# A Mamba-2 scan's decay rows as split products of 64 rows, and a SiLU moved ahead of a copy

### What is the reference?

```python
def step(state, inp):
    x_k, dt_k, B_k, C_k = inp
    acum = jnp.cumsum(dt_k * Ag, axis=1)
    seg = acum[:, :, None] - acum[:, None, :]
    decay = jnp.exp(jnp.where(causal[None, :, :, None, None], seg, -jnp.inf))
    xdt = x_k * dt_k[..., None]
    cb = jnp.einsum('blgn,bsgn->blsg', C_k, B_k)
    y_intra = jnp.einsum('blsgh,bsghp->blghp', cb[..., None] * decay, xdt)
    y_inter = jnp.einsum('blgn,bghpn->blghp', C_k, state) * jnp.exp(acum)[..., None]
    to_end = jnp.exp(acum[:, -1:] - acum)
    new_state = state * jnp.exp(acum[:, -1])[..., None, None] + jnp.einsum(
        'bsgn,bsghp->bghpn', B_k, xdt * to_end[..., None])
    return new_state, y_intra + y_inter
...
y = y.reshape(bsz, s, D_INNER) * jax.nn.silu(z)
```

### What was edited?

In place of one product for each head, each half of a step (four heads) has one product of 64 rows and 512 columns. For this the running sums are also formed turned over (heads on partitions, tokens along the free axis), twice, on partitions 0 to 31 and 32 to 63; VectorE copies them to SBUF; GpSimd rounds them, makes the remainder of the second copy, and spreads them over eight slots of 128 columns with a mask, so that only the head's own slot is not zero. A semaphore `rowD_ready` tells TensorE of it. On ScalarE `z_silu` now stands ahead of `state_copy`. The unused constant `fold` is replaced by two masks.

```diff
-CONSTS = [..., "fold", ...]
+CONSTS = [..., "headmask", "groupmask", ...]
-        "fold": (a % SLOTS) == np.arange(SLOTS)[None, :],
+        "headmask": (a % PER_GROUP) == np.arange(8)[None, :],
+        "groupmask": (a % SSM_HEADS) // 8 == np.arange(4)[None, :],
...
+        rowT, rowT_r = B.twin(TT, P)
+        _, split_r = B.twin(TT, P)
+        _, rowD = B.twin(TT, 8, P)
+        _, pick_r = B.twin(4)
...
                     act.activation(v, v, ACT.Exp).then_inc(dec_ready, 1)
+                if k in (2, 4, 6):
+                    z_silu(k // 2)
                 if 1 <= k <= 4:
                     state_copy(k - 1)
-                if k in (2, 4, 6):
-                    z_silu(k // 2)
...
+            pool.wait_ge(acum_ready, 1)
+            pool.tensor_copy(pick_r[0:64, :], C("groupmask")[0:64, :])
+            link(pool.tensor_copy(split_r[0:64, :, :], rowT[0:64, :, :]))
+            link(pool.tensor_tensor(split_r[32:64, :, :], rowT[32:64, :, :], split_r[32:64, :, :].bitcast(F32),
+                                    ALU.subtract))
+            for c in range(TT):
+                ins = pool.tensor_tensor(rowD[0:64, c, :, :], repeat(split_r[0:64, c, :].bitcast(F32), 8, 64),
+                                         over(C("headmask")[0:64, :], P, rows=64), ALU.mult)
+            ins.then_inc(rowD_ready, 1)
             for k in range(8):
...
             link(dve.tensor_copy(acum, cols(banks[5][:, 0:64], 2)))
+            dve.tensor_copy(rowT[0:64, :, :], cols(banks[5][0:64, 128:384], 2))
             dve.tensor_tensor(toend, banks[5][:, 64:96], acum[:, 0, :], ALU.subtract).then_inc(acum_ready, 1)
...
                         pe.matmul(b[:, 32 * c:32 * c + 32], C("tri_le"), dtA[:, c, :], start=True, stop=True)
+                    for c in range(TT):
+                        for r0 in (0, 32):
+                            pe.matmul(b[r0:r0 + 32, 128 + P * c:256 + P * c], dtA[:, c, :], C("tri_le"),
+                                      start=True, stop=True)
                     pe.matmul(b[:, 64:96], C("ones"), dtA[:, 0, :], start=True, stop=True).then_inc(cum_ps, 1)
...
             pe.wait_ge(cb_ready, 2)
+            pe.wait_ge(rowD_ready, 1)
...
                     if k >= 1:
                         pe.wait_ge(seg_ready, 2 * k - 1 + b)
-                    for i in range(4):
-                        h = 8 * g + 4 * b + i
-                        ins = pe.matmul(banks[2 + b][:, P * i:P * i + P], dtA[:, c, h:h + 1].to_broadcast([P, P]),
-                                        C("tri_le"), start=True, stop=True)
-                    ins.then_inc(rows_ps, 1)
+                    pe.matmul(banks[2 + b][:, :], pick_r[0:64, g:g + 1].to_broadcast([64, P]),
+                              rowD[0:64, c, 4 * b:4 * b + 4, :].rearrange("p a b -> p (a b)"),
+                              start=True, stop=True).then_inc(rows_ps, 1)
```

More of the change, by code:

```diff
@@ L101, in laid_out @@
             "xT": np.asarray(v["x"])[0].reshape(S, KT, P).transpose(2, 1, 0).reshape(P, KT * S)}
-CONSTS = ["ident", "tri_le", "tri_lt", "flip", "sufneg", "negones", "ones", "segmask", "strictmask", "fold", "iota", "iota_low", "passes", "neghalf"]
+CONSTS = ["ident", "tri_le", "tri_lt", "flip", "sufneg", "negones", "ones", "segmask", "strictmask", "headmask", "groupmask", "iota", "iota_low", "passes", "neghalf"]
 def constants():
@@ L198, in view, with over, repeat @@
                 return v
-        def over(ap, *dims):
+        def over(ap, *dims, rows=P):
             n = ap.shape[1]
-            return ap.unsqueeze(2).to_broadcast([P, n, dims[0]])
-        def repeat(ap, n):
-            return ap.unsqueeze(1).to_broadcast([P, n, ap.shape[1]])
+            return ap.unsqueeze(2).to_broadcast([rows, n, dims[0]])
+        def repeat(ap, n, rows=P):
+            return ap.unsqueeze(1).to_broadcast([rows, n, ap.shape[1]])
         def cols(ap, n):
@@ L338, in two_blocks @@
             "dt_ps", "dt_dve", "dt_act", "dtA_ready", "cum_ps"))
+        rowD_ready = sem("rowD_ready")
         acum_ready, decay_ready, conv_done, xc_ready, z_ready = map(sem, (
```

### What does the profiler show before the change?

The page is one execution under the profiler, slowest core; times in us unless marked ns, Lnnn a source line. Parts: engine busy times, 40 slices in busy tenths (PEclk is TensorE's granted clock), DMA queues, the critical chain, the costliest instruction groups (busy, mean ns, idle before and its releaser), DMA issues.

```text
span 874.3 us, 11806 instructions
## 1 busy us (share of the span) xinstructions
PE 779.7 (89%) x4786; PEld 595.2 (68%) x4786; DVE 429.1 (49%) x718; ACT 340.4 (39%) x511; POOL 100.8 (12%) x118
## 2 busy tenths in 40 slices
PE   3999998989997768758999899779998999898997
PEld 2887677765554324428999788668876887686875
DVE  4665354542211011056887555766649545465462
ACT  4663254210000000045557555425437445646331
POOL 0224010000000000010000366520000404000000
PEclk9999589999999889888999999869999999797999
DMA  9967405959999999990455322106553555111201
GB/s 340 354 233 277 185 1 208 424 228 422 421 404 420 421 421 421 406 372 22 177 193 198 140 97 97 49 0 211 187 192 121 176 187 190 49 48 49 91 6 48
DMA packets 60917, 185.47 MB, mean 212 GB/s; under 512 B 4672, under 2 KB 6976, under 8 KB 49600
## 3 DMA queue, kind: packets, MB, share of 16 engines
q1 hardware_dynamic: 60160, 183.36, 55.7%
q10 hardware_dynamic: 704, 1.36, 0.5%
HBM read 183.66 MB, written 1.05 MB: 211 GB/s over the span
## 4 chain that ended last, share of the span: by engine, by line
PE 68%; DMA 10%; DVE 9%; ACT 6%; POOL 3%; issue 2%; SPq 1%; ACTq 0%; DVEq 0%; POOLq 0%
PE bank L1577 10%; PE bank L1579 10%; PE bank L1578 10%; PE bank L1741 4%; DMA x_residual<-in_w_down 3%; DMA ring<-in_w_gate 3%; DMA arena<-in_w_down 3%; PE bank L1836 3%; PE bank L1715 3%; PE bank L1837 3%; PE bank L1838 3%; PE bank L1783 2%; DVE ring_r L1051 2%; PE bank L1643 2%; PE bank L1752 2%; PE bank L2004 2%
## 5 line engine op out<-in xcount | busy, mean ns | idle before, releaser
L1051 DVE TENSOR_TENSOR ring_r<-ring,ring_r 128x2048 fp32r<-128x2048 f32 x72 | 165.8, 2322 | 46.7 <-ACT ring_r L624 46.5
L1577 PE MATMUL bank<-ring_r 128*128 128x512 f32 x352 | 141.6, 402 | 19.7 <-DVE ring_r L1051 14.9
L624 ACT ACTIVATE ring_r<-ring 128x2048 fp32r<-128x2048 f32 x72 | 136.8, 1914 | 36.6 <-PE bank L1579 32.9
L1579 PE MATMUL bank<-ring_r,hT_r 128*128 128x512 f32 x352 | 138.3, 393 | 0.0
L1578 PE MATMUL bank<-ring_r 128*128 128x512 f32 x352 | 138.2, 393 | 0.0
L1577 PEld LDWEIGHTS bank<-ring_r 128*128 128x128 f32 x352 | 66.9, 190 | 34.4 <-DVE ring_r L1051 14.9
L1579 PEld LDWEIGHTS bank<-ring_r,hT_r 128*128 128x128 f32 x352 | 66.8, 190 | 14.5
L1578 PEld LDWEIGHTS bank<-ring_r 128*128 128x128 f32 x352 | 66.9, 190 | 13.6 <-issue 0.5
L1741 PE MATMUL bank<-ring,arena 128*32 128x256 f32 x640 | 65.7, 395 | 9.5 <-DMA ring<-in_w_gate 9.5
L1305 DVE TENSOR_TENSOR wr<-bank,wr 128x256 f32<-128x256 f32 x8 | 3.4, 425 | 132.5 <-ACT wr L746 132.5
L1741 PE MATMUL bank<-arena 128*32 128x256 f32 x384 | 54.0, 430 | 7.8 <-DMA arena<-in_w_gate 7.8
(11 more groups left out here) (280 smaller groups left out, 1392.5 us busy)
## 6 DMA issues: line engine op xcount, KB each, us to landing
ring<-in_w_up SPq DMA_DIRECT2D x28, 1024.0 KB, 24.0
arena<-in_w_gate SPq DMA_DIRECT2D x20, 1024.0 KB, 21.5
ring<-in_m_in SPq DMA_DIRECT2D x20, 1024.0 KB, 7.6
arena<-in_w_down SPq DMA_DIRECT2D x16, 1024.0 KB, 23.0
ring<-in_w_in SPq DMA_DIRECT2D x12, 1024.0 KB, 11.4
ring<-in_w_gate SPq DMA_DIRECT2D x12, 1024.0 KB, 15.4
ring<-in_m_out SPq DMA_DIRECT2D x8, 1024.0 KB, 5.2
ring<-in_ple_gate SPq DMA_DIRECT2D x8, 1024.0 KB, 5.1
```

Of the source, the lines that this page charges most:

```text
L624: act.activation(w_hi(h, of), ring[:, of.slot(of.split[h]), :], ACT.Copy).then_inc(w_hi_ready, 1)
L1051: dve.tensor_tensor(ring_r[:, slot, :], ring[:, slot, :], w_hi(h, of).bitcast(F32), ALU.subtract)\
L1577: pe.matmul(banks[bank0 + t][:, :], a, wh[:, k, :], start=kt == 0, stop=False)
L1579: ins = pe.matmul(banks[bank0 + t][:, :], b, wh[:, k, :], start=False, stop=kt == n_kt - 1)
```

### What were the times without the change?

| what | us |
|---|---|
| time, median of three runs | 876.62 |
| time of the profiled execution | 876.04 |
| its span | 874.3 |
| PE busy | 779.7 (89%) |
| PE weight loads busy | 595.2 (68%) |
| DVE busy | 429.1 (49%) |
| ACT busy | 340.4 (39%) |
| POOL busy | 100.8 (12%) |
| PE's share of the chain that ended last | 68% |

### Faster or slower?

Change in run time: -0.47%.

The changed kernel takes 874.24 us (median of 20 runs, 869.11 to 893.55) beside 877.28 us for the kernel before on the same chips. The ratio is 0.9953, with a 95% interval from 0.9932 to 0.9974: about 4.1 us less, 0.5%. All ratios compare only the faster executions (15 of these 20, and 18 of 20 before), since both kernels also have slower ones of 892 to 897 us, to which the trace of the SiLU moved alone belongs too. The profiled execution took 874.11 us, its span is 872.3 us.

A forecast was written before the change was run, and what follows sets the result against it. TensorE was taken to bound the scan from 490 to 543 us; 5.3 + 0.8 + 0.2 + 2.3 - 0.9 = 7.7 us less takes 876.6 to about 869.0 us, range 864.0 to 874.5 us.

The forecast's parts named there:

- TensorE bounds the scan, and shorter row work shortens its steps.: From 490 to 543 us TensorE was said to bound the scan without a gap but for two waits.
- Two row products cost 0.46 us and a step loses 1.33 us.: In each scan step two products replace 16 row instructions of 1.79 us; over steps 2 to 5, 5.3 us less.
- The rows of step 1 bring 0.8 us.: At the scan's start, step 1's rows, whose second half still waits for VectorE, were put at 0.8 us less.
- The moved SiLU gives 2 x 1.15 us.: In two scan steps the next z product no longer waits 1.15 us for the SiLU: 2.3 us less.
- The turned sums cost 0.9 us.: Eight added instructions of 1.79/16 us each, all on the path where TensorE is busy 19.94 of 20 us: 0.9 us more.
- The tail gives 0.2 us: After 543 us the chain leaves TensorE, so the last two steps' shorter rows bring perhaps 0.2 us.
- GpSimd's chain in a step just holds.: GpSimd finishes both decay halves 1.8 us before TensorE wants them; this slack shrinks by 1.33 us and suffices.
- The way to the slower side, GpSimd's spreading slowing VectorE's convolutions.: Convolutions slow past their slack, TensorE stalls 10 us or more, kernel ends near 879 us; slower by over 1%: 0.05.

### Why was the prediction right in its direction and twice too large?

The forecast was 869.0 us, 7.7 us less than before. The kernel became faster by 0.47% (0.26% to 0.68%), and the trace gives 3.7 us. The main cause of the small result is TensorE's clock at the scan's start: the shorter rows left TensorE idle there, the granted clock fell to 0.50, and this cost 2.2 us where the forecast had counted a gain. The path through the scan was right; one step failed and two terms were mis-sized. (A step is one of the scan's eight passes; its rows are the instructions that write the running sums along the free axis; the z products fill TensorE between the rows of one step and the outputs of the step before it.)

- *TensorE bounds the scan, and shorter row work shortens its steps.* Right. The chain ran through TensorE in all four steps and the steps fell to 9.35 us.
- *Two row products cost 0.46 us and a step loses 1.33 us.* The mechanism was right, the term was mis-sized: a step lost 1.02 us. The pace of a product among others of its kind (0.23 us) was taken for one of 64 rows between others of 128 rows; the pair took 0.65 us and the z product behind it 0.43. With the same products over 128 partitions, the upper 64 zero, the pair took 0.47 us, the z product 0.23 and a step 8.97 us, so the gap belongs to the 64-row operands, behind which the next weight load started together with its product and not 0.23 us ahead of it. The Trainium skill says of this, in "TensorE: Matmul & The Clock Gate", Part 2, "Step-by-step: what each phase is for", that weight loads are pulled ahead of running products where the row groups do not conflict or the load goes to the background buffer. The traces agree that the load behind a 64-row product is not pulled ahead; which of the two conditions fails, no run here shows.
- *The rows of step 1 bring 0.8 us.* This is the step of the prediction that failed. The stretch from the transposes of B to the end of step 0's outputs became 2.0 us longer. What the 32 row instructions of steps 0 and 1 did besides, keeping TensorE active while it waited for VectorE, was not counted: without them it had one row product to do from 489.6 to 492.8 us, the granted clock fell from 1.00 to 0.50 (from 2.4 to 1.2 GHz), and the z products ran at 0.43 in place of 0.23 us until 498 us. With thirteen throwaway products in this wait the clock stayed at 1.00 and the scan was 2.2 us shorter (ratio to before 0.9924 in place of 0.9953); the same filling in a kernel with 128-row products made this stretch 2.5 us shorter (28.01 in place of 30.51 us). The clock fell at this place in all four kernels that had the short rows without the filling. This agrees with the Trainium skill, "TensorE: Matmul & The Clock Gate", Part 1, by which the throttled state is the default and activity releases it.
- *The 0.8 us themselves.* With the wait filled the stretch was 0.2 us shorter than before (28.48 against 28.69 us), and with the products over 128 rows besides it was 0.7 us shorter (28.01 us). So nearly all of the 0.8 us were there to be had, and the 64-row operands took most of what the clock left. VectorE, which the prediction had hold the second half of these rows, did not hold it in the filled kernel: there it followed the last throwaway product without a gap.
- *The moved SiLU gives 2 x 1.15 us.* Right in its mechanism, the size was 2 x 0.97 us as counted by the steps: the two waiting steps took 11.34 us before and the two others 10.37. Moved alone in the old kernel it gave 0.9973 (0.9947 to 0.9998). But the forecast's sum hides that the two parts are not independent. With the SiLU left behind the state's copy, the shorter rows lengthened the wait for it from 0.85 to 1.99 us, so that only the two other steps gained, 1.9 us; the clock's fall took this back, and the time was 0.9992 of before (0.9971 to 1.0013).
- *The turned sums cost 0.9 us.* They cost 0.67 us. *The tail gives 0.2 us*: it gave 0.38 us.
- *GpSimd's chain in a step just holds.* Right: TensorE did not wait for it in any of the four steps, not even at 8.97 us a step.
- *The way to the slower side, GpSimd's spreading slowing VectorE's convolutions.* It did not happen: the twelve convolution instructions beside it took 5.03 us, as before. What it can slow are VectorE's weight splits, and it was 2.4 us away from them: the spreading ended at 443.06 us, the splits began at 445.45 us. When two more GpSimd operations pushed the spreading into the splits, these took 7.68 in place of 4.49 us, TensorE waited 3.3 us, its clock fell behind the wait, and the stretch took 4.7 us more. The Trainium skill, "SBUF — State Buffer", "Who interferes with whom", says that a VectorE instruction with two SBUF inputs contends with a GpSimd one that reads SBUF, and that one with at most one SBUF input does not, outside the two-port modes. The traces agree on both: the splits read two SBUF operands, the convolutions one beside a PSUM bank and a column of scalars.

The misses add up: 2.2 us for the clock, 0.6 us for step 1's rows, 1.2 us for the four steps' rows and 0.35 us for the SiLU, less 0.4 us that the turned sums and the tail did better, is 4.0 us, the difference between 7.7 and 3.7. With the wait filled and the products over 128 rows the trace has the whole 7.7 us: 7.50 us less in the four steps, 0.68 us less up to step 0's outputs, 0.20 us less in the tail and 0.67 us more for the turned sums. The time was 0.9923 of before (0.9897 to 0.9949).

### What carries over to other kernels?

Before shortening TensorE's work, look at where that work fills a wait: there cheaper products save little and may let the clock fall, which is paid in the products behind it. Price a product by a row of its own shape and neighbours; here 64 rows among 128-row products cost more than 128 rows with zeros. And GpSimd's spreading was free here while only the convolutions ran beside it, and cost 4.7 us once it ran beside VectorE's weight splits with their two SBUF operands, so check what follows such work on VectorE's timeline.

### What did the hardware show?

- The granted clock fell though no idle stretch was longer than 2.20 us. From the end of the z block TensorE stood idle for 1.22 us, worked for 1.9 us and stood idle for 2.20 us, during which the clock fell; it worked for 0.8 us, stood idle for 0.24 us and then worked without a gap, for some 5 us still at 0.50. In the old kernel it stood idle for 1.22 us, worked for 2.9 us and stood idle for 1.22 us, and the clock stayed at 1.00.
- The clock can fall when the work is already back. After the wait of 3.3 us for the splits (449.78 to 453.05 us) it fell to 0.50 at about 453.6 us, with TensorE busy, and was 1.00 again from 457 us.
- The low clock did not always last as long: at the scan's start about 6.8 us in three kernels (from 491.4 to 498.2 us in the changed one) and 3.4 us in the one whose GpSimd wrote the zeros with two more operations. That kernel's stretch up to step 0's outputs took 29.60 us in place of 30.68.
- The collision of GpSimd and VectorE costs both: 3.2 us on the two splits and 2.0 us on the two spreading operations. Together the four took 7.94 us from the first start to the last end, where one after another they would take 8.24 us.
